# A conditioned decoder trunk: the scan's input matrices built and transposed in four chunks, eight columns moved to the front, and the row of c spread by TensorE

### What is the reference?

```python
cond = (silu(c) @ w_cond + b_cond).reshape(B, 16, 1024)
# layer 0: S5 scan
h = rmsnorm(x) * (1 + scale) + shift
u = h @ w_in                                  # 64 groups of 16 channels, 64 complex states each
x_re, x_im = associative_scan(lb, bb @ u)     # lb, bb: discretised decay and input matrix
y = gelu(c_re @ x_re - c_im @ x_im + d * u)
x = x + gate * ((y * sigmoid(y @ w_glu + b_glu)) @ w_out)
# PEER: 8 heads x 16 experts a token, one row of u_tab and one of v_tab each
act = gelu(einsum('td,tkd->tk', h, u_tab[ids])) * gates
x = x + gate * einsum('tk,tkd->td', act, v_tab[ids])
# then shared K/V, layer 1: window attention and PEER again, final norm
```

### Which lines change?

Four things are changed together.

- The input matrices are built in four chunks of eight pairs, all four steps in one chunk, instead of one step at a time for all pairs. Each chunk waits for its own part of GpSimd's zeros, and `into_turns` waits for its own chunk. All transposes now stand amid the first condition blocks and none between the products of w_in. ScalarE's copies are moved with them.
- Eight more columns (`FRONT_COLS`) are loaded and worked off at the front, four of them ahead of the norm's modulation and four right behind it. Their loads stand amid the first blocks' and behind w_in's. Three columns of the experts' group 1 (counted from 0), four of group 2 and one of group 3 fall away.
- `c_row` is no longer loaded (512 KB): ScalarE writes eight diagonal matrices, TensorE multiplies them by ones, and ScalarE copies the result.
- The first four late rows are loaded later, behind the front columns; the four stand before `direct_kernels` on TensorE instead of three behind it.

The diff, cut to its core:

```diff
-EARLY_COLS = 30
+FRONT_COLS = 8
+EARLY_COLS = 30 + FRONT_COLS
 
 OWN_COLS = 3
 COND_SLOTS = OWN_COLS + 4
 
+LATE_COLS = (4, 5, 8, 30)
+assert OWN_COLS + sum(LATE_COLS) == P - FIRST_COLS - EARLY_COLS
...
-ROWS_AHEAD = 3
-ROWS_ROUND = (0, 4, 4, 3, 3, 4, 3)
+ROWS_AHEAD = 4
+ROWS_ROUND = (0, 4, 4, 3, 3, 3, 3)
...
-        EARLY_PLACES = [7, 8, 9, 10, 11, 12, 5, 3, 4, 6, 13, 14, 15, 16, 7, 8, 9, 10, 11, 12, 13, 14, 15, 16, 8, 9, 10, 11, 12, 13]
+        EARLY_PLACES = [0, 1, 2, 17] * 2 + [7, 8, 9, 10, 11, 12, 5, 3, 4, 6, 13, 14, 15, 16, 7, 8, 9, 10, 11, 12, 13, 14, 15, 16, 8, 9, 10, 11, 12, 13]
...
-            return (2, 3, 4, 6)[fill] if fill < 4 else 2 + fill % 4
+            return (2, 3, 6)[fill % 3]
...
+            def front(*which):
+                for n in which:
+                    load_place(sp, "early", n)
+
             for i in range(16):
                 load_first(i)
+                if i in (5, 7, 9, 11):
+                    front((i - 5) // 2)
...
-            rows(*range(4))
+            front(*range(4, FRONT_COLS))
             sp.dma_start(small, small_d).then_inc(s_small, 16)
             sp.dma_start(pos_i, pos_d).then_inc(s_small, 16)
-            sp.dma_start(c_row[:], c_row_d).then_inc(s_crow, 16)
             for n in range(SLOTS + len(SPARE_BLOCKS), AT["w_glu"] + SLOTS - 1):
                 load_block(n)
+                if n in (AT["w_glu"], AT["w_glu"] + 1):
+                    rows(2 * (n - AT["w_glu"]), 2 * (n - AT["w_glu"]) + 1)
...
-            load_columns(PHASE_COLS[1] - OWN_COLS)
-            load_columns(PHASE_COLS[2])
-            load_columns(PHASE_COLS[3])
+            load_columns(LATE_COLS[0])
             sp.wait_ge(s_sc, SEEN)
             sp.dma_start(KEYS, keys_d[1]).then_inc(s_keys, 16)
             load_rows("w_kv", range(4))
-            load_columns(PHASE_COLS[4])
+            load_columns(LATE_COLS[1])
             load_rows("w_o", range(4))
-            load_columns(12)
+            load_columns(LATE_COLS[2])
             for i in range(len(LATE_ROWS)):
                 load_late(i)
-            load_columns(32)
+            load_columns(LATE_COLS[3])
...
-            nc.gpsimd.memset(area(22528, 8192), 0.0).then_inc(s_zero, 1)
+            for n in range(B_CHUNKS):
+                for c in range(2):
+                    nc.gpsimd.memset(b_steps[:, c, B_PAIRS * n:B_PAIRS * n + B_PAIRS], 0.0).then_inc(s_zero, 1)
...
+            act.wait_ge(s_silu, 1)
+            for kc in range(KC):
+                nc.scalar.activation(c_row[:, kc * P:kc * P + P], ident[:], ACT.Copy, scale=c_pad[:, kc, 0:1]).then_inc(s_diag, 1)
             act.wait_ge(s_phase, 2)
-            for pr in range(PAIRS):
-                if pr == PAIRS // 2:
-                    root(0)
-                nc.scalar.activation(sinT[:, pr], tt[:], ACT.Identity, scale=sm[:, 74, pr:pr + 1],
-                                     bias=eps_sb[:, 1:2]).then_inc(s_turns, 1)
-            row_out(0)
-            act.wait_ge(s_bwide, 2)
-            for c in range(2):
-                nc.scalar.copy(b_last[:, c], b_steps[:, c, :, STEP - 1]).then_inc(s_blast, 1)
+
+            def whole_turns(pairs):
+
+                for pr in pairs:
+                    nc.scalar.activation(sinT[:, pr], tt[:], ACT.Identity, scale=sm[:, 74, pr:pr + 1],
+                                         bias=eps_sb[:, 1:2]).then_inc(s_turns, 1)
 
             def coarse_turns(pairs):
 
                 for pr in pairs:
                     nc.scalar.activation(cosT[:, pr], tt[:], ACT.Copy, scale=sm[:, 74, pr:pr + 1]).then_inc(s_turns, 1)
 
-            coarse_turns(range(28))
+            whole_turns(range(16))
+            root(0)
             into_out(0)
+            whole_turns(range(16, PAIRS))
+            into_out(1)
+            row_out(0)
...
+            act.wait_ge(s_spreadc, 1)
+            nc.scalar.copy(c_row[:], lower[:].rearrange("p a b -> p (a b)")).then_inc(s_silu, 1)
+            into_out(2)
+            into_out(3)
+            coarse_turns(range(8))
+            into_out(4)
+            into_out(5)
+            coarse_turns(range(8, 16))
+            into_out(6)
+            into_out(7)
...
+            def into_chunk(n):
+
+                pairs = slice(B_PAIRS * n, B_PAIRS * n + B_PAIRS)
+                steps = slice(STEP * B_PAIRS * n, STEP * B_PAIRS * n + STEP * B_PAIRS)
+                by_step = [P, B_PAIRS, STEP, 16]
                 for c in range(2):
-                    st.add(v.tensor_tensor(part[0][:, c], b_in[:, c], e_re[:, j].unsqueeze(2).broadcast_to(wide), ALU.mult))
-                    st.add(v.tensor_tensor(part[1][:, c], b_in[:, 1 - c], b_cross[:, j, c].unsqueeze(2).broadcast_to(wide),
-                                           ALU.mult))
+                    for k, (which, factor) in enumerate(((c, e_re[:, :, pairs]), (1 - c, b_cross[:, :, c, pairs]))):
+                        st.add(v.tensor_tensor(b_part[k][:, c], b_in[:, which, pairs].unsqueeze(2).broadcast_to(by_step),
+                                               factor.rearrange("p j a -> p a j").unsqueeze(3).broadcast_to(by_step), ALU.mult))
                 st.sync()
+                dve.wait_ge(s_zero, 2 * n + 2)
                 for g in range(2):
                     rows = slice(64 * g, 64 * g + 64)
-                    v.tensor_tensor(b_steps[rows, :, :, i, 16 * g:16 * g + 16], part[0][rows], part[1][rows], ALU.add)\
+                    v.tensor_tensor(b_rows[rows, :, steps, 16 * g:16 * g + 16], b_sum[0][rows], b_sum[1][rows], ALU.add)\
                         .then_inc(s_bwide, 1)
 
-            for n, i in enumerate((STEP - 1, *range(STEP - 1))):
-                into_set(i)
+            for n in range(B_CHUNKS):
+                into_chunk(n)
                 dve.wait_ge(s_bwide, 2 * n + 2)
             inverse_root(0)
             dve.wait_ge(s_xin, 32)
             do(v.tensor_tensor(h0, xT[:], NORM_MEM[0][2].unsqueeze(1).broadcast_to([P, KC, T]), ALU.mult))
+            dve.wait_ge(s_silu, 2)
+            early_columns(4)
...
+            early_columns(FRONT_COLS - 4)
...
-            COLUMN_AT = ((), (11, 15, 19), (15, 19, 23, 27), (9, 11, 15, 19), (1, 3, 7, 9, 11, 15, 17, 19, 25),
+            COLUMN_AT = ((), (), (), (11, 15, 19), (1, 3, 7, 9, 11, 15, 17, 19, 25),
...
-                pe.wait_ge(s_bwide, 2 * STEP)
+                pe.wait_ge(s_bwide, 2 * (4 * ch // B_PAIRS) + 2)
...
+            def spread_row():
+
+                pe.wait_ge(s_diag, KC)
+                for half in range(2):
+                    last = mm(bank[half][:, :], ones[:], c_row[:, half * 512:half * 512 + 512], start=True, stop=True)
+                last.then_inc(s_spreadc, 1)
+
             for i in range(4):
                 first_block(i)
             for ch in range(KC):
                 sum_squares(0, ch)
             for i in range(4, 8):
                 first_block(i)
+            spread_row()
+            into_turns(0)
+            first_block(8)
+            into_turns(1)
+            first_block(9)
             first_vector(0)
-            for i in range(8, 14):
-                first_block(i)
-            pe.wait_ge(s_tt, 32)
-            into_turns(0)
+            for ch in range(2, 6):
+                first_block(8 + ch)
+                into_turns(ch)
             first_block(14)
+            into_turns(6)
+            into_turns(7)
             first_block(15)
-            into_turns(1)
             first_vector(1)
...
-            w_in_product(0)
-            into_turns(2)
-            into_turns(3)
-            w_in_product(1)
-            into_turns(4)
-            into_turns(5)
-            w_in_product(2)
-            into_turns(6)
-            into_turns(7)
-            for m in range(3, KC):
+            for m in range(KC):
                 w_in_product(m)
             pe.wait_ge(s_intoev, 2 * KC)
             pulses(0)
             row = 0
-            direct_kernels()
             for _ in range(ROWS_AHEAD):
                 late_block(row)
                 row += 1
+            direct_kernels()
             for ch in range(KC - 1):
...
```

More of the change, by code:

```diff
@@ L108 @@
 BEFORE_GLU, BEFORE_QUERY = 4, 2
-assert sum(GLU_COLS + OUT_COLS + QUERY_COLS) + BEFORE_GLU + BEFORE_QUERY == EARLY_COLS
+assert sum(GLU_COLS + OUT_COLS + QUERY_COLS) + BEFORE_GLU + BEFORE_QUERY == EARLY_COLS - FRONT_COLS
+B_CHUNKS = 4
+B_PAIRS = PAIRS // B_CHUNKS
+ZEROED = 2 * B_CHUNKS
 C_SETS = (1, 3, 2, 4)
-PHASE_COLS = (0, 3, 4, 4, 3)
 COND_AT = {}
@@ L139, in sync, with build @@
         self.eng.wait_ge(self.sem, self.n)
-def build(nc, x_t, own_mask_d, c_col_d, c_row_d, b_cond, norms, ident_d, time_d, w_cond0, w_cond, w_in, w_glu, w_out,
+def build(nc, x_t, own_mask_d, c_col_d, b_cond, norms, ident_d, time_d, w_cond0, w_cond, w_in, w_glu, w_out,
           s5_lam, s5_b, s5_c, s5_d, b_glu, peer_wq0, keys_d, uv_tab0, uv_tab1,
@@ L199, in build @@
         b_steps = area(22528, 2, PAIRS, STEP, 32)
+        b_rows = area(22528, 2, PAIRS * STEP, 32)
```

(48 more changed lines are left out.)

16 lines of the change are left out of this document (4 added, 12 removed).

### What did one profiled run look like?

The page is one execution under the profiler, slowest core; times in us unless marked ns, Lnnn a source line. Parts: engine busy times, 40 slices in busy tenths (PEclk is TensorE's granted clock), DMA queues, the critical chain, the costliest instruction groups (busy, mean ns, idle before and its releaser), DMA issues.

```text
span 952.3 us, 8979 instructions; the slowest of 8 cores (839.4 to 952.3 us)
## 1 busy us (share of the span) xinstructions
PE 572.4 (60%) x2976; PEld 255.3 (27%) x2976; DVE 626.6 (66%) x1530; ACT 162.0 (17%) x378; POOL 246.8 (26%) x259
## 2 busy tenths in 40 slices
PE   4699988883555556457664454545658565435555
PEld 1388558862111021003110020101212123201112
DVE  7897865577466667665764537765666568876663
ACT  5766211122000110201010010001021013100001
POOL 3025030102133332332331222332433200033430
PEclk9799989987675576666677775675878777755565
DMA  8985999989999999999999999999999989999992
GB/s 277 279 262 152 331 293 330 319 292 314 340 344 331 342 338 337 338 341 338 337 337 337 338 339 342 325 343 342 399 406 394 352 304 298 313 326 336 331 363 87
DMA packets 60174, 305.85 MB, mean 321 GB/s; under 512 B 9952, under 2 KB 10592, under 8 KB 35296
## 3 DMA queue, kind: packets, MB, share of 16 engines
q0 software_dynamic: 32480, 216.55, 65.7%
q1 hardware_dynamic: 26928, 88.02, 27.8%
q10 hardware_dynamic: 720, 0.71, 0.2%
HBM read 305.12 MB, written 0.13 MB: 321 GB/s over the span
## 4 chain that ended last, share of the span: by engine, by line
DMA 44%; PE 27%; DVE 17%; issue 7%; POOL 3%; ACT 1%; POOLq 0%; DVEq 0%; SPq 0%; ACTq 0%
DMA big<-uv_tab,big 38%; PE upper L1890 12%; DVE big L1405 4%; PE lower L1658 3%; PE lower L1749 3%; POOL big L715 3%; DMA ring<-peer_wq 2%; DMA big<-w_cond 1%; DMA scan_cols<-w_cond 1%; DVE cond_late L1059 1%; DMA ring<-w_glu 1%; PE inner L1907 1%; DMA ring<-w_out 1%; DVE big L1208 1%; PE inner L1701 1%
## 5 line engine op out<-in xcount | busy, mean ns | idle before, releaser
L1890 PE MATMUL upper<-big 128*32 128x512 f32 x768 | 316.8, 896 | 295.3 <-DVE big L1417 295.3
L715 POOL DMA_INDIRECT big<-uv_tab,big x192 | 201.4, 1049 | 535.8 <-PE upper L1890 364.5
L1890 PEld LDWEIGHTS upper<-big 128*32 128x32 f32 x768 | 61.6, 140 | 524.2 <-issue 523.0
L1405 DVE SCALAR_TENSOR_TENSOR big<-big,inner 128x1024 bf16<-128x1024 f32 x96 | 117.2, 1221 | 111.6 <-DMA big<-uv_tab,big 79.5
L1405 DVE SCALAR_TENSOR_TENSOR pT_before<-big,inner 128x1024 bf16<-128x1024 f32 x96 | 117.2, 1221 | 108.4 <-DMA big<-uv_tab,big 98.1
L920 ACT ACTIVATE act_gelu<-big 128x2 f32<-128x2 f32 x96 | 19.5, 203 | 555.4 <-DVE big L1405 555.4
L1658 PE MATMUL lower<-big,ring 128*128 128x160 f32 x384 | 61.0, 318 | 11.0 <-DMA ring<-peer_wq 5.0
L1658 PEld LDWEIGHTS lower<-big,ring 128*128 128x128 f32 x384 | 57.1, 203 | 15.3 <-DMA ring<-peer_wq 5.2
L531 POOL DMA_DIRECT2D big<-w_cond x28 | 15.1, 540 | 82.1 <-DVE big L1059 45.6
L1059 DVE SCALAR_TENSOR_TENSOR cond_late<-cond_late,c_row 128x1024 f32<-128x1024 f32 x28 | 33.8, 1220 | 0.0
L1059 DVE SCALAR_TENSOR_TENSOR big<-big,c_row 128x1024 f32<-128x1024 f32 x28 | 33.3, 1218 | 0.0
(11 more groups left out here) (320 smaller groups left out, 742.6 us busy)
## 6 DMA issues: line engine op xcount, KB each, us to landing
cring<-w_cond SPq DMA_DIRECT2D x31, 512.0 KB, 9.1
big<-w_cond POOLq DMA_DIRECT2D x28, 512.0 KB, 10.2
cond_late<-w_cond SPq DMA_DIRECT2D x28, 512.0 KB, 7.5
big<-w_cond SPq DMA_DIRECT2D x22, 512.0 KB, 8.4
scan_cols<-w_cond SPq DMA_DIRECT2D x9, 512.0 KB, 12.7
ring<-w_glu SPq DMA_DIRECT2D x8, 512.0 KB, 7.6
ring<-w_out SPq DMA_DIRECT2D x8, 512.0 KB, 8.5
ring<-peer_wq SPq DMA_DIRECT2D x8, 512.0 KB, 10.4
```

What stands on the lines that cost most here:

```text
L715: nc.gpsimd.indirect_dma_start(gathered[:, n % GATHERS], None, UV_TAB[g // SEEN], bass.IndirectOffsetOnAxis(ids[:, g % 3, s:s + 1], 0), bo ...
L1405: v.scalar_tensor_tensor(dump[n % 2], gathered[:, k, 0:D], 1.0, h_tok, ALU.mult, ALU.mult, accum_out=act_sum[:, g % 2, s:s + 1]).then_inc( ...
L1890: done = mm(bank[SUM_BANKS[half]][part, :], spread[:, g % 2, s], gathered[:, k, D + half * 512:D + half * 512 + 512], start=s < QUAD, stop ...
```

### How long did it take before?

| | us |
|---|---|
| median of 3 runs | 961.03 (959.9 to 965.83) |
| the profiled execution's own time | 954.08 |
| its span on the slowest core (core 3) | 952.3 |
| spans of the eight cores | 839.4 to 952.3 |
| busy on that core: TensorE, VectorE, ScalarE, GpSimd | 572.4, 626.6, 162.0, 246.8 |
| DMA | 305.85 MB, mean 321 GB/s |

### What was expected?

The prediction took the kernel as bound by data for most of its time, except a stretch at the front paced by TensorE and VectorE. Its terms, -12.4 + 3.4 = -9.0 us, gave 952 us, range 944 to 961.

### Did it help?

Change in run time: +1.1%.

Over 7 runs the kernel took 969.14 us in the median (960.77 to 970.92), the kernel before 960.61 us (956.64 to 965.83). The ratio is 1.0108, with a 95% interval of 1.0076 to 1.0140.

What follows compares the result with a forecast made beforehand.

Steps and rivals of the forecast that it cites:

- 12.4 us saved beside the gathers: Beside the gathers: eight columns of 0.524 MB, 4.19 MB together, leave the path; at 338 GB/s that saves 12.4 us.
- 3.4 us paid at the front: Ahead of the first scan round: 2.4 us of unhidden VectorE work plus 1 us of queuing start the scan 3.4 us later.
- 9.8 us less 7.4 us of idle time: VectorE at the front: eight columns at 1.22 us are 9.8 us; idle 2.67 and 4.76 us hide 7.4, leaving 2.4 us.
- The 1 us that I had added: Loads at the front: the first condition blocks queue behind 2 MB of columns, an estimated 1 us.
- a relief of TensorE: Between w_in's products: TensorE is spared three transpose groups of about 1.9 us, but first pulses would merely wait for VectorE.
- The room in the DMA engines: Front, 72 to 96 us: DMA share only 0.55 at 159 GB/s; at 338 GB/s 4.3 MB more could have moved.
- The rival named in the prediction: Two megabytes ahead of w_in and later late rows delay the front 13 us or more; 962 us or more; slower-by-over-1% chance 0.07.

### Why was the prediction wrong?

I had predicted 952 us, from 12.4 us saved beside the gathers and 3.4 us paid at the front. The kernel took 969.14 us in the median beside 960.61 us before. The prediction failed at two steps: the front's price, which was 15.0 us and not 3.4, and the order of the late loads, which I had put at nothing and which cost 8.9 us.

**The main cause.** Two stages lost more than the gathers gained. Over the eight cores the front (up to the first gather) became 15.0 us longer and the stretch between the layers 8.9 us, against 11.1 us gained beside the gathers. The stretch between the layers is the cause whose removal alone takes nearly all of the loss away: with only the late loads' order mended (two loads of columns moved behind twelve rows of w_o and of layer 1's query weights in SyncE's queue), the kernel took 961.3 us, 1.0018 of before (0.9982 to 1.0054), where the change had 1.0108 (1.0076 to 1.0140), and the stretch was back at +0.3 us. The front's loss is the reason why no gain is left.

**The gain beside the gathers: the mechanism was right, and 12.4 us was near.** I had put eight columns of 0.524 MB at 338 GB/s at 12.4 us. Mean over the cores it was 11.1 us, and 9.3 us in the two kernels with the old order on TensorE and ScalarE. On core 3, which sets the time, one profile of each kernel shows only 4.8 us: between the first and the last gather of layer 0 the DMA engines moved 3.7 MB less (180.11 in place of 183.82 MB), but at 342 instead of 346 GB/s. The 346 is the one that stands out. Two kernels with the new order and all eight columns beside the gathers again moved 184.0 and 183.5 MB there at 341 and 342 GB/s and took 539.2 and 536.0 us, where the kernel before took 530.8 and the changed one 526.0, and the profiled execution of before was 6.5 us under its median. So one profile each does not settle what core 3 gained.

**The front's price, 3.4 us: this term was wrong, and it was wrong twice.** With no column moved, the new order made the front 13.6 us longer, and with the old order the eight columns made it 10.4 us longer. The two do not add up to 15.0, as their waits overlap.

- I had counted the columns on VectorE as work, 9.8 us less 7.4 us of idle time. For the first four that was right: with the old order on TensorE, the modulation (the norm's result times the condition) started at 48.00 us instead of 45.81, as the 2.2 us that remained of four columns behind 2.67 us of idle time. The 1 us that I had added for the blocks queuing behind the columns' loads was about right, 0.7 us at the last product of the condition vectors on TensorE, but it hid behind those four columns. For the second four I had left out that they have to be loaded. Their loads stand in SyncE's queue behind loads that wait for TensorE, and with the old order VectorE stood 6.9 us for them on top of 4.9 us of work. With the second four taken away again, the first scan round came at 87.24 us instead of 93.96.
- I had taken the new order of the transposes for a relief of TensorE, because three groups of about 1.9 us leave the products of w_in, and had put its price at nothing. It is the reverse: they now stand ahead of the last condition blocks and of the vectors that everything waits for. The new order, with no column moved, took 971.1 us, 1.0138 of before (1.0065 to 1.0212), and started the modulation at 55.51 us. Most of that delay hangs on one copy of ScalarE: it now stands behind the first copies of transposes as well as behind sixteen table instructions, and TensorE stood 4.5 us for it. With that copy first the modulation started at 48.57 us and the kernel took 964.1 us, 1.0062 of before (1.0016 to 1.0107).

**The step that was missing.** I had given the order of the queue of loads behind the moved columns no term. It holds the order "some columns, then twelve rows of w_o and of layer 1's query weights, then the other columns", and each load waits until the column seven before it is worked off. Eight columns were moved, but the loads of columns ahead of the rows fell only from 26 to 20, so that the last of them waited for a column that is worked off after the last gather. It stood for 26.4 us, and the twelve rows behind it were issued from 782.5 us on instead of 749.0. That cost 8.9 us.

**The room in the DMA engines that I had pointed to was not used.** I had meant the eight loads to fit the stretch from 72 to 96 us, where the engines were busy for 0.55. All eight were issued before 60 us, and that stretch stood at 0.53 afterwards.

**The rival named in the prediction** was a front late by 13 us or more that eats the gain, and a time of 962 us or more. The front's 15.0 us and the time fit it, but its two reasons (two megabytes ahead of w_in, and the later release of the condition's late rows) are not the main ones: with both kept, but only four columns at the front, the old order on TensorE and ScalarE and SyncE's later queue in order, the first scan round was 3.2 us late and the front 5.2 us.

**What the eight columns are worth by themselves.** With the old order on TensorE and ScalarE and the two loads moved behind the twelve rows, the eight columns at the front cost the front 10.6 us and give 9.3 us beside the gathers: 955.9 us, 0.9979 of before (0.9943 to 1.0015). So moving them was worth nothing measurable even without the losses by the new order and by the queue. About 5 us of delay at the first gather stay with four columns at the front, and their cause is open.

### What carries over to other kernels?

When work is moved along an in-order queue, write down for every load what it waits for and whether that wait now falls into another stage; here two loads too many ahead of twelve others cost 8.9 us, and moving them behind took that to 0.3 us with the same bytes. Before a gap in DMA use is filled, look at who waits for the data and from when on the queue can issue it: here the eight loads could not be placed in the hole at all, and the four that VectorE needed last kept it waiting 6.9 us. And an engine that is "only" moving results out (ScalarE here, busy for 17% of the span) is on the critical path wherever another engine's next instruction needs its copy, so its order wants to be drawn up by need and not by kind.

### What did the runs show of the hardware?

- TensorE waited 4.47 us for a copy, and taking the wait away brought VectorE's modulation 6.9 us forward. The granted clock fits the difference: it stood at 0.61 and 0.54 in the two windows of 4 us from 36 us on, where the wait ended at 36.61 us, and at 1.00 in the same windows without the wait. The same four matmuls took 1.92 us at the lower clock and 1.05 us otherwise.
- Between the first and the last gather of layer 0, with the DMA engines busy for 0.98 to 0.99, core 3 moved its data at 341 to 346 GB/s in eight kernels, and core 7 at 349 to 353. The rate did not follow the bytes: on core 3 it was 346 with 183.8 MB in the kernel before, 341 with 184.0 MB in the new order with no column moved, and 344 with 180.0 MB in the old order with all eight moved. So a saving of 3.7 MB (10.7 us at 346 GB/s, an estimate) cannot be read on one core from one profile each; the mean over eight cores showed 11.1 us.
